# One tile and two heads routed before the first expert rows of each layer, the rest between expert groups

**Profile.** How to read it: one execution, slowest core, us unless ns; L and a number is a source line. 1 busy time by engine, 2 the same in 40 slices (tenths; PEclk the granted TensorE clock), 3 DMA queues, 4 the chain that set the end, 5 groups by cost and what they waited for, 6 DMA issues and landing times. The chain is left out here.

```text
span 2972.5 us, 25924 instructions
## 1 busy us (share of the span) xinstructions
PE 2301.2 (77%) x6880; PEld 1198.6 (40%) x6880; DVE 1663.3 (56%) x4027; ACT 889.1 (30%) x2675; POOL 968.9 (33%) x772
## 2 busy tenths in 40 slices
PE   6876595898678696978878777978865967877776
PEld 3635352464325362533323233546653622222222
DVE  1654568646685666677435444454446695554555
ACT  1110133434433333333323323222101343333333
POOL 0000233332253334333323333310002335747764
PEclk8887797998789898988999998989977989999999
DMA  6463597997689998989999998962335979999997
GB/s 229 142 198 121 224 411 300 372 400 304 263 345 368 350 390 358 382 334 383 411 386 410 413 382 351 412 236 85 113 106 200 402 302 390 420 395 420 420 421 329
DMA packets 240961, 957.18 MB, mean 322 GB/s; under 512 B 17208, under 2 KB 136120, under 8 KB 141888
## 3 DMA queue, kind: packets, MB, share of 16 engines
q0 software_dynamic: 110592, 805.36, 66.6%
q1 hardware_dynamic: 130256, 150.49, 15.1%
HBM read 954.63 MB, written 1.15 MB: 322 GB/s over the span
## 5 line engine op out<-in xcount | busy, mean ns | idle before, releaser
L755 PE MATMUL expert_sum<-ring,diag 128*128 128x512 f32 x3072 | 1463.2, 623 | 433.5 <-ACT diag L941 432.1
L613 POOL DMA_INDIRECT ring<-in_uv,rows_idx x768 | 968.7, 1261 | 1974.5 <-PE expert_sum L755 849.9
L1339 DVE CUSTOM_DVE_ANT_0 ring<-ring,h 128x1024 f32<-128x1024 f32 x768 | 924.3, 1223 | 766.1 <-DMA ring<-in_uv,rows_idx 762.1
L755 PEld LDWEIGHTS expert_sum<-ring,diag 128*128 128x128 f32 x3072 | 576.6, 197 | 1291.8 <-issue 655.6
L933 ACT ACTIVATE gel<-dots 128x1 f32<-128x1 f32 x768 | 153.7, 200 | 1087.5 <-DVE dots L1339 1087.1
L941 ACT ACTIVATE diag<-con,wexp 128x128 f32<-128x128 f32 x768 | 308.4, 402 | 25.1
L637 PE MATMUL bank<-ht,w 128*128 128x256 f32 x1216 | 273.4, 385 | 5.1 <-ACT ht L846 3.2
L637 PEld LDWEIGHTS bank<-ht,w 128*128 128x128 f32 x1216 | 233.8, 193 | 46.8 <-issue 15.5
L936 ACT ACTIVATE wexp<-gel,gates 128x1 f32<-128x1 f32 x768 | 226.1, 294 | 39.7
L637 PE MATMUL bank<-w,ht 128*128 128x256 f32 x960 | 214.3, 385 | 2.5 <-ACT ht L910 1.5
L637 PE MATMUL bank<-w,cvec 128*2 128x256 f32 x768 | 177.0, 390 | 41.2 <-DMA w<-in_w_mod 41.2
(11 more groups left out here) (148 smaller groups left out, 1185.3 us busy)
## 6 DMA issues: line engine op xcount, KB each, us to landing
w<-in_w_mod SPq DMA_DIRECT2D x48, 1024.0 KB, 10.1
w<-in_w_q SPq DMA_DIRECT2D x24, 1024.0 KB, 6.6
w<-in_ml_w_in SPq DMA_DIRECT2D x18, 1024.0 KB, 6.0
w<-in_ab_w_in SPq DMA_DIRECT2D x14, 1024.0 KB, 5.8
ring<-in_uv,rows_idx POOLq DMA_INDIRECT x768, 13.6
w<-in_ab_w_out SPq DMA_DIRECT2D x8, 1024.0 KB, 9.8
rows<-mod_d SPq DMA_DIRECT2D x14, 512.0 KB, 7.4
w<-in_ml_w_out SPq DMA_DIRECT2D x4, 1024.0 KB, 4.8
```

What stands on the lines that cost most here:

```text
L613: pool.indirect_dma_start(out=ring[:, j % RING, :], out_offset=None, in_=a[f"uv{l}"][:, :], in_offset=bass.IndirectOffsetOnAxis(ap=rows_id ...
L755: mm = pe.matmul(expert_sum[:, c * 512:(c + 1) * 512], diag[:, j % NDIAG, :], ring[:, j, D + c * 512:D + (c + 1) * 512], start=(first and ...
L1339: dve.tensor_tensor_reduce(out=r, in0=r, in1=h[:, t, :], scale=1.0, scalar=0.0, op0=ALU.mult, op1=ALU.add, accum_out=dots[:, b:b + 1]).the ...
```

**Old kernel.**

| | before |
|---|---|
| median of 3 runs | 2975.74 us (2974.53 to 2977.44) |
| span of the profiled execution | 2972.5 us |
| PE busy | 2301.2 us (77%) |
| DVE busy | 1663.3 us (56%) |
| ACT busy | 889.1 us (30%) |
| gather queue (q0) | 805.36 MB, 66.6% of 16 engines' span |
| HBM read | 954.63 MB, 322 GB/s over the span |

**Computes.**

```python
def peer(h, w_q, sub_k1, sub_k2, u_tab, v_tab):
    def block(xb):                                   # 128 tokens
        qh = (xb @ w_q).reshape(PEER_BLOCK, PEER_HEADS, 2, PEER_DK // 2)
        s1 = jnp.einsum('thd,hkd->thk', qh[:, :, 0], sub_k1)
        s2 = jnp.einsum('thd,hkd->thk', qh[:, :, 1], sub_k2)
        v1, i1 = lax.top_k(s1, PEER_TOPK)            # 16 of 128 keys, twice
        v2, i2 = lax.top_k(s2, PEER_TOPK)
        cand = (v1[..., :, None] + v2[..., None, :]) ...
        sc, pos = lax.top_k(cand, PEER_TOPK)
        eid = jnp.take_along_axis(cid, pos, axis=-1)
        g = jax.nn.softmax(sc, axis=-1)
        act = jax.nn.gelu(jnp.einsum('thed,td->the', u_tab[eid], xb), approximate=False)
        return jnp.einsum('the,thed->td', (g * act), v_tab[eid])
x = layer_norm(ALPHA * x + g1l * yl, ln1_g[i], ln1_b[i])
x = layer_norm(ALPHA * x + g2l * peer(modulate(x, sh2l, sc2l), ...), ln2_g[i], ln2_b[i])
```

**Modification.** The two early places get a walk of their own, early(). "post" and "ln2" (now "pin") are split by tile: post0, pin0 for the first tile, post1, pin1 for the second. Router heads 0 and 1 are computed for the first tile alone (ra0, ra1); after two heads are picked and "begin" has staged two groups, the second tile is normed and rb0, rb1 compute its two heads. Heads 2 to 7 are units of both tiles as before, now all between expert groups. Tiles 0 and 4 are picked in three parts (2, 2 and 4 heads), the other tiles in two. A third unit of w_q is loaded ahead.

```diff
+EARLY = ((0, 0), (1, 1))
+PICKS = [(t, h0, nh) for t in range(6) for h0, nh in (((0, 2), (2, 2), (4, 4)) if t in (0, 4) else ((0, 4), (4, 4)))]
...
-        o += [("chan", 0, s)] + parts("merge", 4, 0, s) + [("post", 0, s), ("ln2", 0, s)]
-        return o + parts("r", 8, 0, s)[:4]
+        o += [("chan", 0, s)] + parts("merge", 4, 0, s)
+        return o + ([("post", 0, s), ("pin", 0, s)] + parts("r", 8, 0, s)[:4] if s else [])
...
-    walk = mods[:4] + [("norm", 0, 0)] + mods[4:] + mixer0(0) + picks(0)[:2] + [("begin", 0, 0)]
+    walk = mods[:4] + [("norm", 0, 0)] + mods[4:] + mixer0(0)
...
-    first_experts(0, 0, 0)
+    def early(l, s, t):
+        nonlocal walk
+        r = parts("r", 8, l, s)
+        walk += [("post0", l, s), ("pin0", l, s), ("ra0", l, s), ("ra1", l, s)] + picks(t)[:2] + [("begin", l, 0)]
+        walk += [("post1", l, s), ("pin1", l, s), ("rb0", l, s), ("rb1", l, s)]
+        experts(1)
+        walk.append(r[2])
+        experts(1)
+        walk += [r[3]] + picks(t)[2:4]
+        experts(1)
+        walk += r[4:6]
+        for st in r[6:8]:
+            experts(1)
+            walk.append(st)
+        experts(1)
+        walk += picks(t)[4:]
+        for k in range(2):
+            experts(1)
+            walk += picks(t + 1)[2 * k:2 * k + 2]
+
+    early(0, 0, 0)
     experts(1)
-    spread(mixer0(1) + picks(2)[:2], 2 * GPT - 10)
+    spread(mixer0(1) + picks(2)[:2], 2 * GPT - 11)
...
-    walk += [("heads", 1, 1)] + parts("merge", 4, 1, 1) + [("post", 1, 1), ("ln2", 1, 1)] + parts("r", 8, 1, 1)[:4]
-    walk += picks(4)[:2] + [("begin", 1, 0)]
-    first_experts(1, 1, 4)
-    experts(2 * GPT - 7)
+    walk += [("heads", 1, 1)] + parts("merge", 4, 1, 1)
+    early(1, 1, 4)
+    experts(2 * GPT - 8)
...
             def post(st):
...
+                if early:
+                    unit(a["w_q"][l], 2 * UW)
...
-                    pool.wait_ge(eid_ready, 2 * p + 1)
+                    pool.wait_ge(eid_ready, PICK_NO[p, 0] + 1)
...
+            def router_tile(i):
+                def stage(st):
+                    name, l, s = st
+                    if name == "ra0":
+                        pe.wait_ge(loads["keys"], 16 * (2 * l + s + 1 - l))
+                    if i == 0:
+                        held[part(st)] = next_unit()
+                    for c in range(2):
+                        by_channel(J[st] + c, held[part(st)], c, i * P, (i + 1) * P)
+                    n = J[st] + 2
+                    open_bank(n)
+                    for c in range(2):
+                        job_drained(pe, J[st] + c)
+                        mm = pe.matmul(bank(n)[:, c * NK:(c + 1) * NK], qh[:, c, 0:P], keys[:, 2 * part(st) + c, :], start=True, stop=True)
+                    mm.then_inc(bank_full[n % NB], 1)
+                return stage
```

More of the change, by code:

```diff
@@ L68, in kind, with tiles_of @@
 def kind(name):
-    return name if name in ("ln1", "ln2") else name.rstrip("0123456789")
+    return name if name == "ln1" else name.rstrip("0123456789")
 def part(st):
     return int(st[0][len(kind(st[0])):])
+def tiles_of(st):
+    name, _, s = st
+    return [NS * s + part(st)] if name != kind(name) else [NS * s + i for i in range(NS)]
+EARLY = ((0, 0), (1, 1))
+PICKS = [(t, h0, nh) for t in range(6) for h0, nh in (((0, 2), (2, 2), (4, 4)) if t in (0, 4) else ((0, 4), (4, 4)))]
+PICK_NO = {(t, h0): n for n, (t, h0, _) in enumerate(PICKS)}
+PICK_HEADS = {(t, h0): nh for t, h0, nh in PICKS}
 def order():
@@ L95, in mixer0 @@
                 o += mods[4 + 3 * c:7 + 3 * c] + [conv[4 + c]]
-        o += [("chan", 0, s)] + parts("merge", 4, 0, s) + [("post", 0, s), ("ln2", 0, s)]
-        return o + parts("r", 8, 0, s)[:4]
+        o += [("chan", 0, s)] + parts("merge", 4, 0, s)
+        return o + ([("post", 0, s), ("pin", 0, s)] + parts("r", 8, 0, s)[:4] if s else [])
     def picks(t):
-        return [(f"pick{x}{half}", t // 4, t) for half in range(2) for x in "ab"]
+        return [(f"pick{x}{h0}", t // 4, t) for n, h0, _ in PICKS if n == t for x in "ab"]
     mods = [("mod", 0, k) for k in range(8)]
-    walk = mods[:4] + [("norm", 0, 0)] + mods[4:] + mixer0(0) + picks(0)[:2] + [("begin", 0, 0)]
+    walk = mods[:4] + [("norm", 0, 0)] + mods[4:] + mixer0(0)
     q = 0
@@ L163 @@
 COST = {"ln1": 12, "gate": 8, "val": 8, "q": 8, "kv": 8, "rope": 14, "sc": 12, "av": 0, "conv": 8, "chan": 12, "merge": 8,
-        "post": 15, "ln2": 12, "r": 10, "picka": 7, "pickb": 9, "mod": 5, "mk": 6, "mv": 6, "mg": 5}
+        "post": 15, "pin": 12, "r": 10, "picka": 7, "pickb": 9, "mod": 5, "mk": 6, "mv": 6, "mg": 5}
 def sooner(walk, kinds):
@@ L196, in plan @@
 def plan(walk):
-    base, n, units = {}, 0, []
+    base, n, units, opened = {}, 0, [], {}
     for st in walk:
@@ L209, in plan @@
             units.append(n - 1)
-        elif k == "r":
+        elif k in ("r", "ra"):
             units.append(base[st] + 1)
+            opened[st] = len(units) - 1
+        elif k == "rb":
+            units[opened[f"ra{part(st)}", l, s]] = base[st] + 1
     return base, units
@@ L238, in build @@
     first, second = (VECTOR_WALK.index(("close", p, 0)) for p in range(2))
-    assert first < VECTOR_WALK.index(("chan", 0, 1)) < VECTOR_WALK.index(("ln2", 0, 1)) < second
+    assert first < VECTOR_WALK.index(("chan", 0, 1)) < VECTOR_WALK.index(("pin", 0, 1)) < second
     with ExitStack() as ctx:
@@ L431, in _ @@
             unit_no = [0]
-            ROWS_USERS = [st for st in WALK if st[0] in ("ln1", "ln2", "merge3")]
+            ROWS_USERS = [st for st in WALK if st[0] in ("ln1", "pin", "pin1", "merge3")]
             def load_unit(src):
@@ L472, in mod @@
                 if l == 1 and k == NW:
-                    sp.wait_ge(eid_ready, 8)
+                    sp.wait_ge(eid_ready, PICK_NO[4, 0])
                     sp.dma_start(bms[1], a["b_mod"][1].partition_broadcast(2)).then_inc(loads["bmod"], 16)
@@ L546, in post @@
             def post(st):
-                _, l, s = st
+                name, l, s = st
+                if name == "post1":
+                    return
+                early = name == "post0"
                 unit(a["w_q"][l], 0)
@@ L551, in post, with pin @@
                     mod_row(1, 1, 5, gmod[:, 1, :], "gmod")
-                shift_scale(l, s, 3, ("ln2", l, s))
+                shift_scale(l, s, 3, ("pin1" if early else "pin", l, s))
                 sp.dma_start(keys[:, :, :], a["keys"][l]).then_inc(loads["keys"], 16)
-            def ln2(st):
-                _, l, s = st
+                if early:
+                    unit(a["w_q"][l], 2 * UW)
+            def pin(st):
+                name, l, s = st
+                if name == "pin0":
+                    return
                 sp.wait_ge(lngb_used, (1 + 2 * s) if l == 0 else 5)
@@ L565, in router @@
                 c = part(st)
-                if c >= 2:
+                if c >= (3 if (l, s) in EARLY else 2):
                     unit(a["w_q"][l], UW * c)
@@ L590, in _ @@
             walk_all({"mod": mod_first, "ln1": ln1, "gate": gate, "val": val, "q": q, "kv": kv, "chan": chan, "merge": merge,
-                      "post": post, "ln2": ln2, "r": router, "mq": mlstm_in(0), "mk": mlstm_in(512),
+                      "post": post, "pin": pin, "r": router, "mq": mlstm_in(0), "mk": mlstm_in(512),
                       "mv": mlstm_in(1024), "mo": mlstm_in(2048), "gatesum": gatesum, "mg": mg}, lambda q, k: None)
@@ L646, in turn, with by_channel @@
                 mm.then_inc(bank_full[n % NB], 1)
-            def by_channel(n, wu, c):
-                group(n, bank(n)[:, 0:ST], [(wu[:, k, c * P:(c + 1) * P], ht[:, k, :]) for k in range(KD)])
+            def by_channel(n, wu, c, lo=0, hi=ST):
+                group(n, bank(n)[:, 0:hi - lo], [(wu[:, k, c * P:(c + 1) * P], ht[:, k, lo:hi]) for k in range(KD)])
             def by_token(n, wu, i):
@@ L666, in turn_h @@
                     pe.wait_ge(loads["con"], 32)
-                s = st[2]
-                for i in range(NS):
+                for i, t in enumerate(tiles_of(st)):
                     h_tiles[0] += 1
@@ L672, in turn_h @@
                         n = J[st] + 2 * i + j
-                        turn(n, [(bank(n)[:, c * P:(c + 1) * P], h[:, NS * s + i, (4 * j + c) * P:(4 * j + c + 1) * P]) for c in range(4)])
-                jobs_drained(pe, J[st] + 3)
+                        turn(n, [(bank(n)[:, c * P:(c + 1) * P], h[:, t, (4 * j + c) * P:(4 * j + c + 1) * P]) for c in range(4)])
+                jobs_drained(pe, J[st] + 2 * len(tiles_of(st)) - 1)
             def channels(st):
@@ L747, in router @@
                     mm.then_inc(bank_full[n % NB], 1)
+            held = {}
+            def router_tile(i):
+                def stage(st):
+                    name, l, s = st
+                    if name == "ra0":
[11 more added lines that the diff above has]
+                return stage
             def experts(q0, count):
@@ L860, in turn_h @@
                     square_root(4)
```

(102 more changed lines are left out.)

6 lines of the change are left out of this document (3 added, 3 removed).

**After the run.** The edit cost 0.60% of the run time.

| | before | after |
|---|---|---|
| median | 2975.71 us (2971.71 to 2977.44, 5 runs) | 2993.93 us (2987.48 to 2994.07, 5 runs) |
| ratio | | 1.0060 (95% interval 1.0042 to 1.0079) |
| span of the profiled execution | 2972.5 us | 2992.1 us |
| PE busy | 2301.2 us | 2314.7 us |
| DVE busy | 1663.3 us | 1670.2 us |

A forecast was written before the change was run, and what follows sets the result against it. A chain from merge to staged indices, then the gather stream, was taken to bound; starting 38 us sooner, less what is given back, nets 15 us, twice, less 4: 27 us, so 2949 us, range 2926 to 2968.

The forecast's parts named there:

- gathers start 38 us sooner: Chain ahead of first gather: 12 us of norm and modulation, 1.6 transposes, 16.4 router units, 7.5 pick removed; some 38 us.
- 23 of them are given back: After staging, per layer: stream idle 15 us, one more weight unit 2.5, r4 and r5 in a row 5; net gain 15.
- the 27 us of gain: Whole kernel: net 15 us in each of two layers, less 4 us for mixer work; faster given 0.83.
- A one-tile unit still takes 7.5 us: Router units on TensorE: 256-column matmuls take 223 ns, 128-column transposes 207, so narrowing to one tile saves little.
- The second tile's work holds the first dot product: After staging: norm, transposes, two router units and top-16 free slot 0 at about 39 us; ring full at 25, 15 idle.
- From the first gather on the gather stream bounds, so time gained ahead of it counts fully: Gather stream from first indices: 41 gathers in 100 us at DMA share 1.01; earlier start counts fully, every pause is paid.
- One more weight unit moves under the gathers: Weight loads beside the gathers: one more unit takes 2.5 us from the gather stream.
- Router units r2 and r3 and the new pick fit beside the gathers: Between expert groups: two router units (16.4 us) and half the pick (7.5) leave the chain, with no cost charged there.
- r4 and r5 in a row cost 5 us: Between expert groups: two router units in a row hold TensorE 16 us, costing 5 us.
- Mixer work with one group fewer to hide it costs 4 us: Mixer work: one expert group fewer hides it, so 4 us come off the gain of both layers.
- The way to the other side was 2990 us: One-tile units push TensorE and VectorE behind the gathers until first groups end, losing 20 us more per layer; slower given 0.08.

**Why the prediction was wrong.**

The prediction said: gathers start 38 us sooner in each of two layers, 23 of them are given back, and the net 15 us count fully, since the gather stream bounds from the first row on. Measured was 18 us slower (2993.9 against 2975.7 us). In the profiled executions, from the end of merge (the last stage of the mixer), layer 0 lost 9.2 us and layer 1 lost 8.8. The step that failed is the last one, with the term that it rests on: two router units and a pick that the change moves between the expert groups were put at nothing, and the gather stream did not stay the bound.

**The main cause, by experiment**: the new order puts router unit r3 (one head for both tiles) and the pick of heads 2 and 3 back to back between the second and third expert group. VectorE takes its work in that order. It finished the second group, spent 5 us on the top-16 steps of r2 (the choice of 16 of 128 keys), waited 8.87 us for the scores of r3, and then spent 15 us on its top-16 steps and the pick; no dot product ran for 29 us. TensorE stood idle for 16.69 us, no slot of the eight-row ring came free, and the DMA share fell to 0.11. The dot products, which had been 18 us ahead of the kernel before at the first row and 25 us at the second group, were level with it at the third (136.1 us after merge in both). With r2 and r3 both ahead of the second group and the pick behind it, all else kept, the ratio to the kernel before went from 1.0060 to 1.0002 (0.9991 to 1.0014). The same reordering in a kernel that norms and routes both tiles at once took the ratio from 1.0066 to 1.0004. With such a pause alone put into the kernel before, that kernel took 1.0036 times as long (1.0022 to 1.0051).

This accounts for the 18 us by which the change is slower. It does not account for the 27 us of gain that did not come either: see the last paragraph of this section.

The Trainium skill, "PSUM — Partial Sum Buffer", section "Engine vs sequencer instructions", states that ScalarE, VectorE and GpSimd queues are strict FIFO. The trace agrees: the DMA engines worked at full share until about 2330, so rows for the third group had landed, and VectorE took the first of them at 2337.7, without a wait, only when the pick was done.

Point by point:

- **The gathers start 38 us sooner: right, a little low.** The indices were staged 41.6 us after merge in place of 83.3.
- **A one-tile unit still takes 7.5 us: wrong.** At a granted clock of 1.00 its 32 matmuls of 128 columns took 3.74 us, 117 ns each; 32 matmuls of 256 columns took 7.07. Half the columns, half the time. The prediction had taken 207 ns from 16 transposes, but those are the first work of TensorE after 25.94 us of idleness, at a mean granted clock of 0.65 in the kernel before (2216 to 2221 us). The changed kernel's first eight transposes, after 15.43 us idle, ran at 0.50 (1.2 GHz), the second one-tile unit, ra1, at 1.00 (2.4 GHz). The duration of the transposes said nothing of 128 columns at full clock. The unit ra0, between the two, took 5.45 us for the same 32 matmuls, at a mean granted clock of 0.66. This error was against the change and so does not explain the miss.
- **The second tile's work holds the first dot product: right.** It came 31.0 us after staging. Eight slots could be filled in that time and no more. How little the split of tiles is worth is shown by the kernel with both tiles normed together and two heads picked: it staged 19 us later and had its first dot product 4 us sooner, and its ratio was the same, 1.0066 (1.0043 to 1.009).
- **From the first gather on the gather stream bounds, so time gained ahead of it counts fully: the step that failed.** It was read from a later stretch of layer 1 without router or pick (41 gathers in 100 us). For the start of the kernel before it holds as well: from the staging of the first indices to the fifth group the DMA share was 0.97 over 96 us, with the units r4 to r6 between the groups. Only behind the fifth group, where the picks stand, did it fall, to 0.69 from 2404 to 2473. It does not hold for the changed kernel, where r2, r3 and another pick stand there too, which before had stood in time without gathers: from the staging to the fifth group the DMA share was 0.77 over 141 us. Of these 141 us the gathers took 90, as before; 32 were idle, against 3, and 19 went to other loads, against 3. So the piece took 45 us longer, and the start had gained 42.
- **One more weight unit moves under the gathers, 2.5 us: too small.** In the same piece of layer 1 the changed kernel moves 6.3 MB of weights and norm parameters beside the gathers, the kernel before 1.05: 15 us more of the DMA engines' time. How much of that fell in time that was idle anyway was not isolated.
- **Router units r2 and r3 and the new pick fit beside the gathers: wrong, and this is the term that turned the sign.** The sum gave r2, r3 and the added pick nothing. It did not ask in which order VectorE reaches them, and that a dot product behind them has to wait.
- **r4 and r5 in a row cost 5 us: the pause is there, its cost was not isolated.** VectorE waited 17.28 us for r4. A pause of the same kind stands in both kernels whose time equals the one before, 15.95 us for r4 in the one that keeps the split of tiles: from the third to the fifth group they took 45 us, the kernel before, with one unit fewer there, 43.
- **Mixer work with one group fewer to hide it costs 4 us: not isolated.** Layer 0, where mixer stages follow, lost 9.2 us, layer 1, where none do, 8.8.
- **The way to the other side was 2990 us, by one-tile units that push TensorE and VectorE behind the gathers.** The time was near, the reason was not: without one-tile units the ratio stayed at 1.0066.

What stays open: with the pause removed, the kernel starts its gathers 22 to 42 us sooner in each layer and ends level with the one before (ratios 1.0004 with both tiles at once, 1.0002 with the split). In layer 1 the lead after merge was 18 to 22 us at the first row, 8 at the third group, none at the fourth, 6 at the fifth, and 1 to 4 at the thirteenth, behind the last pick. From the staging to the fifth group the DMA engines idle 22 us with the split of tiles and 12 without it, against 3 before, and other loads take 19 and 10 us, against 3. These add up to the 36 and 16 us by which that piece is longer, and so to most of the lead. That the engines idle for r2, r3 and the added pick, now between the groups, fits the groups' times, but no run isolated it.

**What to carry to other kernels.**

Starting a stream earlier by moving work from ahead of it to between its steps pays only if each step has room on every engine, in the order in which that engine takes its queue. For each moved piece, read when its input is ready on the other engine, and put independent work of the stream between the producer and the consumer; two pieces that depend on each other across engines, side by side in an in-order queue, put the wait and the work into one pause, and here that pause was 29 us long, where eight rows in the ring are 20 us of gathers. That a stream bounds before a change does not say that it still bounds once more work stands between its steps.

**What was unexpected of the hardware.**

A ring filled ahead of its consumer gives a head start of one group and no more. With eight slots full, the changed kernel's second group started its dot products 13.6 us after the first (72.6 and 86.2 us after merge) and then went on at the pace of the gathers, which were issued only as slots came free; GpSimd waited 92.8 us in seven waits for TensorE between 2244 and 2420.

A pause makes the next work dearer too: after TensorE's idle time at 2330 to 2340 (granted clock 0.50) the next group's 32 matmuls took 16.95 us, against 14.00 us for the group at 2301, which followed router work at a granted clock of 1.00:

```profile
2301.08 14.00 PE L815 MATMUL expert_sum<-ring,diag 128*128 128x512 f32 x32
```

The Trainium skill, "TensorE: Matmul & The Clock Gate", section "What you observe", states that of 64 bf16 matmuls run back to back the first are spaced almost twice as far apart as the last. By the clock column this trace agrees: the granted clock was 0.50 from 2340 to 2346, in the first matmuls of that group, and 1.00 from 2346 to 2350.

A pause of the same kind was paid in one place and did not show in another: put into the kernel before, it cost 12.1 us from merge to the last row in layer 1, where nothing but expert groups follows the picks. In layer 0, where mixer stages follow, the 33rd group began no later than before (936.7 against 940.5 us after merge, one execution each). That the mixer stages have the slack is the likely reason; no run isolated it.
